# Moving the gate-row product of a mixture's expert outputs from the eviction on VectorE to GpSimd

**Trace summary.** The page is one execution under the profiler, slowest core; times in us unless marked ns, Lnnn a source line. Parts: engine busy times, 40 slices in busy tenths (PEclk is TensorE's granted clock), DMA queues, the critical chain, the costliest instruction groups (busy, mean ns, idle before and its releaser), DMA issues. The chain is left out here.

```text
span 1422.6 us, 23126 instructions
## 1 busy us (share of the span) xinstructions
PE 1184.7 (83%) x6473; PEld 952.0 (67%) x6474; DVE 901.3 (63%) x1824; ACT 535.7 (38%) x915; POOL 545.4 (38%) x545
## 2 busy tenths in 40 slices
PE   6697899999999866799999418999999999999400
PEld 1122699999999765688887317778778787788300
DVE  1114659898899848555655595556676666643398
ACT  0200453535544360222222204445556545533232
POOL 1012022112222043556565243455565455444264
PEclk9897899999999888899999658999999999999755
DMA  8990011011111055244444408888899798654582
GB/s 260 363 349 4 1 38 59 16 43 59 59 59 43 16 183 180 94 147 162 144 162 134 154 15 290 217 216 207 231 268 269 203 269 207 147 111 97 133 310 111
DMA packets 114671, 214.47 MB, mean 151 GB/s; under 512 B 17669, under 2 KB 67337, under 8 KB 114597
## 3 DMA queue, kind: packets, MB, share of 16 engines
q1 hardware_dynamic: 93903, 163.20, 33.5%
q0 software_dynamic: 20736, 50.89, 16.2%
HBM read 153.36 MB, written 85.96 MB: 168 GB/s over the span
## 5 line engine op out<-in xcount | busy, mean ns | idle before, releaser
L1523 PE MATMUL bank<-parts 128*128 128x256 f32 (+2 forms) x1616 | 570.0, 353 | 37.4 <-POOL parts L567 17.5
L1525 PE MATMUL bank<-parts 128*128 128x256 f32 (+2 forms) x1616 | 553.0, 342 | 0.0
L1524 PE MATMUL bank<-parts 128*128 128x256 f32 (+2 forms) x1616 | 552.3, 342 | 0.0
L1523 PEld LDWEIGHTS bank<-parts 128*128 128x128 f32 x1616 | 309.0, 191 | 78.5 <-issue 20.8
L1525 PEld LDWEIGHTS bank<-parts 128*128 128x128 f32 x1616 | 308.4, 191 | 35.6
L1524 PEld LDWEIGHTS bank<-parts 128*128 128x128 f32 x1616 | 309.3, 191 | 31.9
L1470 PE MATMUL bank<-ident,arena 128*128 128x128 f32 (+4 forms) x788 | 118.3, 282 | 26.2 <-DVE arena L1166 8.5
L1470 PEld LDWEIGHTS bank<-ident,arena 128*128 128x128 f32 (+4 forms) x788 | 94.3, 147 | 54.9 <-issue 11.6
L545 POOL TENSOR_TENSOR arena<-arena 128x256 f32<-128x256 f32 (+1 forms) x36 | 26.1, 728 | 270.3 <-DVE h_last L1082 247.5
L1351 DVE TENSOR_TENSOR parts<-arena,parts x90 | 104.8, 1220 | 17.9 <-ACT parts L855 17.9
L880 ACT ACTIVATE arena<-bank,w_now 128x512 f32<-128x512 f32 x96 | 66.1, 689 | 127.3 <-PE bank L1525 73.0
(11 more groups left out here) (258 smaller groups left out, 1544.5 us busy)
## 6 DMA issues: line engine op xcount, KB each, us to landing
ada_arena<-in_w_ada SPq DMA_DIRECT2D x12, 2048.0 KB, 11.0
arena<-in_w_gate SPq DMA_DIRECT2D x16, 1024.0 KB, 5.8
arena<-in_w_up SPq DMA_DIRECT2D x16, 1024.0 KB, 9.4
arena<-in_w_down SPq DMA_DIRECT2D x16, 1024.0 KB, 13.1
arena<-in_x_prompt SPq DMA_DIRECT2D x8, 1024.0 KB, 6.6
yT_d<-arena SPq DMA_DIRECT2D x16, 512.0 KB, 4.4
arena<-yT_d SPq DMA_DIRECT2D x16, 512.0 KB, 4.7
arena<-in_x_prompt SPq DMA_DIRECT2D x16, 512.0 KB, 3.3
```

The lines of the kernel that those rows point to most:

```text
L1523: pe.matmul(out, x_hi, w_hi, start=start, stop=False)
L1524: pe.matmul(out, x_hi, w_lo, start=False, stop=False)
L1525: return pe.matmul(out, x_lo, w_hi, start=False, stop=stop)
```

**Timings so far.**

| What | Value |
|---|---|
| Time, median of 3 runs (lowest to highest) | 1424.78 us (1421.13 to 1426.93) |
| Profiled execution: time / span | 1424.33 us / 1422.6 us |
| PE busy | 1184.7 us (83%) |
| DVE busy | 901.3 us (63%) |
| ACT busy | 535.7 us (38%) |
| POOL busy | 545.4 us (38%) |
| DVE output evictions, L1385, x96 | 69.2 us, mean 749 ns |
| ACT output evictions, L880, x96 | 66.1 us, mean 689 ns |
| DVE low parts of expert weights, L1351, x90 | 104.8 us, mean 1220 ns |
| Issue of the last adding store, and what the chain shows from there to the first final load | 1336.88 us, 5.91 us |

**Computes.**

```python
top_v, top_i = lax.top_k(e_sel, TOP_K)
top_w = jax.nn.softmax(top_v, axis=-1) * jnp.take_along_axis(p_group, g_sel[:, None], axis=1)
...
hg = jnp.einsum('nd,edf->nef', un, w_gate)
hu = jnp.einsum('nd,edf->nef', un, w_up)
h = jax.nn.silu(hg) * hu * comb[:, :, None]
y = jnp.einsum('nef,efd->nd', h, w_down)
...
y_moe = _hier_moe(u2, w_group, b_group, w_route, b_route, w_gate, w_up, w_down)
x = _layer_norm(ALPHA * x + (1.0 + g2[:, None]) * y_moe, ln2_g, ln2_b)
```

**Modification.** DVE no longer evicts the outputs. ACT evicts both banks into `y_raw` with no hand-over to DVE in between, and POOL multiplies `y_raw` by the gate row into `y_sb`, in SBUF, before the adding store of the same slot. ACT waits for POOL's product of two slots before when it reuses a buffer. TensorE and DVE's weight copy wait for ACT's eviction alone.

```diff
@@ -622,9 +622,10 @@
 
             def scatter(s, b, before=None):
 
-                pool.wait_ge(S["y_dve"], 2 * s + 2)
                 pool.wait_ge(S["y_act"], 2 * s + 2)
                 o.did(pool.tensor_copy(dst_now[b][:].unsqueeze(2), dst_i[:, :, ds(s, 1)]))
+                pool.tensor_tensor(y_sb[b], y_raw[b], g2_row, ALU.mult).then_inc(S["y_scaled"], 1)
+                pool.wait_ge(S["y_scaled"], s + 1)
                 o.wait()
                 if before is not None:
 
@@ -641,6 +642,7 @@
                 pool.wait_ge(S["xgT_mm"], 2 * n - 2)
                 gather(n, n % 2)
                 if n == 4:
+                    pool.wait_ge(S["g2_in"], 16)
                     pool.wait_ge(S["dump_in"], 16)
                     pool.wait_ge(S["dst_ok"], 1)
                 if n >= 4:
@@ -872,11 +874,9 @@
                 act.wait_ge(S["w_now_ok"], s + 1)
                 act.wait_ge(S["dn_mm"], s + 1)
                 if before is not None:
+                    act.wait_ge(S["y_scaled"], s - 1)
                     act.wait_ge(S[f"yr{b}"], 16 * before)
                 for h in range(2):
-                    if h == 1:
-
-                        act.wait_ge(S["y_dve"], 2 * s + 1)
                     act.activation(y_raw[b][:, 512 * h:512 * h + 512], bank[5 + h][:, :], ACT.Copy,
                                    scale=w_now[b][:, 0:1]).then_inc(S["y_act"], 1)
 
@@ -1362,7 +1362,6 @@
                 if not first:
 
                     dve.wait_ge(S["y_act"], 2 * s - 2)
-                    dve.wait_ge(S["y_dve"], 2 * s - 2)
                 dve.tensor_copy(w_now[b][:], slot_w[:, ds(s, 1)]).then_inc(S["w_now_ok"], 1)
                 dve.wait_ge(S["sil_ok"], s + 1)
                 dve.tensor_tensor(hid, sil, bank[2 + b][:, F:2 * F], ALU.mult).then_inc(S["hid_ok"], 1)
@@ -1371,19 +1370,6 @@
                 dve.wait_ge(S["hT_hi_ok"], s + 1)
                 dve.tensor_tensor(hT_lo[:, :, :], bank[4][:, 0:F].rearrange("p (k n) -> p k n", n=P),
                                   hT_hi[:, :, :].bitcast(F32), ALU.subtract).then_inc(S["hT_lo_ok"], 1)
-
-            def y_evac(s, b, before=None):
-                dve.wait_ge(S["w_now_ok"], s + 1)
-                dve.wait_ge(S["dn_mm"], s + 1)
-                if before is not None:
-                    dve.wait_ge(S[f"ys{b}"], 16 * before)
-                for h in (1, 0):
-                    cols = slice(512 * h, 512 * h + 512)
-                    if h == 0:
-
-                        dve.wait_ge(S["y_act"], 2 * s + 1)
-                    dve.scalar_tensor_tensor(y_sb[b][:, cols], bank[5 + h][:, :], w_now[b][:, 0:1], g2_row[:, cols],
-                                             ALU.mult, ALU.mult).then_inc(S["y_dve"], 1)
 
 
             dve.wait_ge(S["w0_lo"], E_PARTS)
@@ -1395,12 +1381,10 @@
             x_evac(1)
             hT_evac(0)
             split_next(slots[0], range(GU_PARTS))
-            dve.wait_ge(S["g2_in"], 16)
             for s in (1, 2):
                 hidden(s, s % 2, first=s == 1)
                 x_evac(s + 1)
                 split_next(slots[s - 1], range(GU_PARTS, E_PARTS))
-                y_evac(s - 1, (s - 1) % 2)
                 hT_evac(s)
                 split_next(slots[s], range(GU_PARTS))
             with dve.Fori(1, SLOTS // 2 - 1) as j:
@@ -1410,15 +1394,12 @@
                     hidden(s, 1 - b)
                     x_evac(s + 1)
                     split_next(slots[0], range(GU_PARTS, E_PARTS))
-                    y_evac(s - 1, b, j)
                     hT_evac(s)
                     split_next(slots[1], range(GU_PARTS))
             s = SLOTS - 1
             hidden(s, 1)
             split_next(next_expert(s - 1), range(GU_PARTS, E_PARTS))
-            y_evac(s - 1, 0, SLOTS // 2 - 1)
             hT_evac(s)
-            y_evac(s, 1, SLOTS // 2 - 1)
 
 
             def f_stats(t, n=P):
@@ -1733,7 +1714,6 @@
                 pe.wait_ge(S["w_lo"], e * E_PARTS + E_PARTS)
                 if not first:
                     pe.wait_ge(S["y_act"], 2 * s)
-                    pe.wait_ge(S["y_dve"], 2 * s)
                 for h in range(2):
                     for k in range(F // P):
                         last = product(bank[5 + h][:, :], hT_hi[:, k, :], hT_lo[:, k, :], e & 1, GU + k * D + 512 * h,
```

**Effect.** New time over old: 1.0136, so slower.

The kernel after takes 1441.80 us (median of 4 runs, 1441.44 to 1443.53) against 1424.41 us for the kernel before (4 runs). The ratio is 1.0136, 95% interval 1.0116 to 1.0156: 17.4 us more. The profiled execution has a span of 1439.7 us, 17.1 us more than before.

What follows compares the result with a forecast made beforehand. The prediction took TensorE to set the pace in the expert stage, waiting only for DVE's low part of the tokens. It summed 1424.8 - 4 (lighter DVE) + 2 (tail) to near 1423 us, range 1417 to 1430.

Steps and rivals of the forecast that it cites:

- TensorE sets the pace: Expert stage, 1040 to 1120 us: TensorE busy 77.97 of 80 us, its only sizeable wait 14.3 us for DVE's low parts.
- the stall of DVE's weight pieces: Expert switches: POOL's product stretching DVE's pieces in SBUF; no term in the sum 1424.8 - 4 + 2.
- strongest way to slower: At 15 expert switches POOL's product stretches DVE's pieces by a microsecond, about 1438 us; slower by over 0.5% had chance 0.15.
- two prices for the same shape: POOL's new 128x1024 product per slot: 2.4 us by L662 and 3.35 us by L585.
- The tail: After the last slot's eviction: 2.4 us product, about 0.1 us signal, less about 0.5 us simpler eviction: +2 us.
- The gain of the lighter DVE: Expert switches where ACT waited for a late DVE: a fifth to a third of 14.3 us saved, 3 to 5 us.
- The fear for POOL's budget: Per expert slot, POOL's product barely fits idle time of about 2.5 us for ACT's eviction and 0.95 us for the store.

**Why the prediction was wrong.**

**What was forecast and what came.** The forecast was 1423 us, no change, with 1417 to 1430 us as range; it came to 1441.80 against 1424.41 us, ratio 1.0136 (1.0116 to 1.0156).

**The main cause.** POOL's product and DVE's weight pieces both read operands in SBUF, and while the product runs, a piece of DVE with two inputs in SBUF stands still. At 14 of the 15 changes of expert (the first has no product yet) the product starts together with DVE's four pieces or up to 1.3 us before them. The kernel before took 4.63 us for such a group; after the change twelve took 5.6 to 6.3 us, two took 6.90 and 7.04 us, and the 90 pieces 122.7 us instead of 104.8. With the product left out the kernel took 1420.64 us, with only the product and the waits for it added to the kernel before 1445.65 us, both against 1424.05 us. With memsets, which only write, of about 2.0 us in the product's place the groups were at 4.63 us, and the kernel took 1416.16 against 1420.97 us; with half of the product, which in nearly all groups ends just ahead of the pieces, 1420.69 against 1420.97 us. The Trainium skill states the rule in "SBUF — State Buffer", section "Who interferes with whom": a DVE instruction with two SBUF inputs contends with a GpSimd instruction that reads SBUF, not with one that only writes it. By that rule the product stalls the pieces and the memsets do not, and the runs agree, 5.59 against 4.63 us. On the same page, in "SBUF: two separate sides", the Trainium skill says that whichever of the two starts first holds the port pair that they share for its whole instruction. The traces agree where one of the two is well under way: a DVE piece that begins 1.31 us behind a product waits for its end, and a product that begins while the second of two DVE pieces runs took 3.38 us instead of 2.4. Where the two begin almost together the traces do not show that order: at 1186.55 us a DVE piece was recorded 0.13 us before the product, and it was the piece that waited (3.63 us, 1.21 + 2.42) and not the product (2.41 us). In the kernel before a sum of DVE's was recorded 0.16 us before a product, at 626.44 us, and there the product waited. What decides between two such close starts stays open.

```profile
L1351 DVE TENSOR_TENSOR parts<-arena,parts x90: 1205/1211/3632, 872.5 to 1259.3; - x90
```

This line of the kernel after (minimum, median and maximum in ns) is the signature: the median is that of an undisturbed piece, and a few carry all of the loss, so that the mean of 1414 ns describes none of them.

**How 17.9 us on DVE became 17 us of time.** The prediction said that TensorE sets the pace and waits only at DVE's chain; that was right, and it is why the stall had no slack to hide in. TensorE already waited 14.3 us for that chain before. From DVE's first weight piece to the start of the last eviction, the windows before and after are (window, its length, then busy time of PE, PEld, DVE, ACT and POOL, granted clock as a share of full speed, DMA share, GB/s):

```profile
873.37:1334.47 461.10, 444.15 (x2144) 363.84 (x2142) 274.15 (x417) 230.06 (x370) 231.35 (x320) 0.99 0.77 202
```

```profile
872.46:1349.63 477.17, 448.09 (x2139) 366.27 (x2137) 222.02 (x323) 225.36 (x369) 356.72 (x367) 0.98 0.74 194
```

The stretch is 16.1 us longer. In 12.1 us of that TensorE is idle, and in 3.9 us it is busy with practically the same matmuls (2144 and 2139 records). The granted clock fits this second part: its mean is 0.98 where it was 0.99. In the kernel after, TensorE waits 1.16 us up to 1111.20 and 1.99 us up to 1113.63 us. Then its matmuls start 0.42 us apart up to 1116.8 us, where 0.23 us is usual: the granted clock is at its lower level, 1.2 GHz, and no longer at 2.4 GHz, with a mean of 0.67 over the second of these windows:

```profile
1108.00:1112.00 4.00, 2.48 (x12) 1.54 (x10) 4.00 (x7) 3.55 (x5) 3.61 (x4) 1.00 0.41 50
1112.00:1116.00 4.00, 2.37 (x6) 1.89 (x7) 3.01 (x5) 0.06 (x1) 3.83 (x4) 0.67 0.68 120
1116.00:1120.00 4.00, 4.00 (x18) 3.25 (x17) 0.00 (x0) 0.00 (x0) 2.94 (x4) 0.90 0.96 321
```

**The step that failed.** The prediction put the stall of DVE's weight pieces at nothing in its sum; it measured 17.9 us on DVE. It had named this very mechanism as its strongest way to slower, a microsecond at each of 15 changes of expert and 1438 us, and the size was near (17.9 us over the 14 changes that meet a product is 1.3 us each). It was put aside because in the final stage DVE and POOL are busy 69.59 and 45.69 of 93 us, so that they overlap, while DVE's sum of two tiles was said to stay at 1.22 us. That the engines overlap is not that these two kinds of operation do. The timeline of the kernel before shows what the overlap was made of:

```profile
1351.54 2.33 POOL L662 TENSOR_TENSOR arena<-arena 128x1024 f32<-128x1024 f32 x1 [11.78 <-ACT arena L922]
...
1351.85 2.03 DVE L1445 SCALAR_TENSOR_TENSOR rs_z<-mv_z,rs_z 128x1 f32<-128x1 f32 x1
...
1353.90 1.22 DVE L1451 TENSOR_TENSOR arena<-arena 128x1024 f32<-128x1024 f32 x1
...
1355.05 1.28 DVE L1434 BATCH_NORM_STATS2 st<-arena 128x6 f32<-128x512 f32 x2
...
1355.24 2.34 POOL L662 TENSOR_TENSOR arena<-arena 128x1024 f32<-128x1024 f32 x1 [1.37 <-ACT arena L922]
...
1356.86 0.73 DVE L1445 SCALAR_TENSOR_TENSOR rs_z<-mv_z,rs_z 128x1 f32<-128x1 f32 x1
1357.61 1.22 DVE L1451 TENSOR_TENSOR arena<-arena 128x1024 f32<-128x1024 f32 x1
...
1414.67 2.33 POOL L662 TENSOR_TENSOR arena<-arena 64x1024 f32<-64x1024 f32 x1
...
1414.74 3.35 DVE L1451 TENSOR_TENSOR arena<-arena 128x1024 f32<-128x1024 f32 x1 [2.34 <-POOL arena L662]
```

The sum of two tiles (L1451) waits for a product, and in 16 of its 17 runs it begins when no product is running. 1.22 us is the time of these. The one that begins beside a product, at 1414.74 us, takes 3.35 us, so that the mean of the sixteen full-size sums is 1.36 us. What overlaps is L1434, which has one input. And the stall is there: L1445, with two inputs in SBUF and one column, needs 0.16 us undisturbed, and in 14 of its 17 runs it takes 0.73 to 2.03 us, the two above to within 0.01 us of the end of POOL's product.

The other order of the two was in the trace of before as well. The prediction had POOL's product at two prices for the same shape, 2.4 us and 3.35 us. The dearer one stands in the earlier LayerNorm stage, where it begins just behind a sum of DVE's:

```profile
626.44 1.23 DVE L1166 TENSOR_TENSOR arena<-arena 128x1024 f32<-128x1024 f32 x1
626.60 3.31 POOL L585 TENSOR_TENSOR arena<-arena 128x1024 f32<-128x1024 f32 x1 [1.45 <-ACT arena L804]
```

The product ends 2.24 us after the sum does, which is nearly its undisturbed 2.33 to 2.4 us. So the trace of before held the evidence against the forecast.

**The tail was right.** It was put at +2 us. From the start of the last eviction to the last adding store it is 2.41 us before (1334.47 to 1336.88) and 4.23 us after (1349.63 to 1353.86), +1.8 us. The eviction saved 0.2 us of the 0.5 us that were put down for it (1.47 us before, 1.27 us after). From that store to the end it is the same, 85.7 and 85.8 us.

**The gain of the lighter DVE is not settled.** It was put at 3 to 5 us, off the 14.3 us that TensorE waits for the tokens' low parts. Without the product these waits are 10.3 us, but the ratio of the times, 0.9987 (0.9971 to 1.0004), is not clear of no gain. With the memsets the waits are 2.4 us and the ratio is 0.9966 (0.9952 to 0.9980), a gain of 4.8 us although the tail is longer, which is more than was forecast. Why the memsets do better than leaving the product out is not shown; the two kernels also differ in what ACT waits for before it reuses a buffer, the landing of the adding store in the one without the product and POOL's signal in the one with the memsets.

**The fear for POOL's budget was idle.** POOL's product was said to fit barely. It did fit: no wait of TensorE or ACT for POOL shows in the stage, and the memsets that occupy POOL for about 2.0 us per slot cost nothing.

**What to carry to other kernels.**

Before an elementwise operation that reads SBUF goes to POOL, list DVE's operations that have two inputs in SBUF and may be running at the same moment; on the path, each meeting costs up to the whole of POOL's operation (2.4 us here), whatever the shares of busy time say. Look for the stall in single durations, minimum, median and maximum of one form, and in small operations that take far more than their size, not in means or in the sum of two engines' busy time. A shorter POOL operation that ends ahead of DVE's piece is free; one of twice the length cost 17 us.

**What the runs showed of the hardware.**

- A POOL product that reads SBUF and a DVE operation with two inputs in SBUF exclude each other for a whole instruction, in both orders: 3.63 us for a DVE piece of 1.21 us, 3.38 us for a POOL product of 2.4 us. It holds for small DVE operations too: 2.03 us for one of a single column that needs 0.16 us.
- A DVE operation with one input in PSUM and one in SBUF was untouched: the low parts of the hidden rows (128x256) begin in most slots together with the product, and their median is 425 ns in both kernels.
- POOL memsets of 1024 columns (951 ns) did not touch a DVE operation with two inputs in SBUF: 4.63 us for four pieces, 1270 ns for the longest single one, and 1267 ns in the kernel before.
- Behind two waits of TensorE of 1.16 and 1.99 us its matmuls started 0.42 us apart instead of 0.23 us for about 2.7 us, so these two waits cost more than their own length.
